# Normalisation junctions of a decoder trunk: one bank emptied ahead of the last third, the last squares summed on TensorE

## The diff under test

The last square of norms 1, 2, 5 and 6 is no longer added by GpSimd; TensorE adds it with a second matmul into the same bank. A small activation loads ScalarE's root table ahead of the last tile's squares. In the first pair of slots ScalarE empties bank 0 after the high halves of the second third, not after the third one's; the first turn of the FFN loop is taken out of the loop for that. The last third's sum of norm 5 is issued inside part (0, 1), ahead of its sixth tile, instead of behind the part.

```diff
@@ -97,7 +97,9 @@
 
 NORMS = [KT, KT, KT, QT, CT, KT, KT]
 SQ_BASE = [NC * sum(NORMS[:i]) for i in range(len(NORMS) + 1)]
-ADD_BASE = [NC * sum(n - 1 for n in NORMS[:i]) for i in range(len(NORMS) + 1)]
+BY_PE = (1, 2, 5, 6)
+ADDS = [n - 2 if i in BY_PE else n - 1 for i, n in enumerate(NORMS)]
+ADD_BASE = [NC * sum(ADDS[:i]) for i in range(len(NORMS) + 1)]
 SS_BANKS = {0: (7, 3, 7), 1: (7, 3, 7), 2: (7, 3, 5), 3: (7, 5, 6), 4: (3, 4, 7), 5: (7, 3, 5), 6: (7, 3, 5)}
 SS_AFTER = {(0, 2): KT, (1, 2): 3 * KT + KT, (4, 2): 9 * KT + QT}
 SAMPLE_NORM = {0: 0, 1: 1, 2: 2, 5: 3}
@@ -172,6 +174,11 @@
 
 def cols(c):
     return slice(c * CW, (c + 1) * CW)
+
+
+def last_at(inst, c):
+
+    return 0 if c == 0 else 1 + (ADD_BASE[inst] + NC * (KT - 3) + c) % 2
 
 
 def one(ap):
@@ -229,6 +236,10 @@
             used[stage] = at + int(np.prod(shape[1:])) * 4 + 31 & ~31
             assert used[stage] <= ARENA, (name, used[stage], ARENA)
             return nc.alloc_sbuf_tensor_at(name, shape, dt, offset=at0 + at)
+
+        def last_square(inst, c):
+
+            return (rs, sq[0], sq[1])[last_at(inst, c)]
 
         b_adaT = vec0[:, 0:96].rearrange("p (l i) -> p l i", l=2)
         gT = vec0[:, 96:128].rearrange("p (s l k) -> p s l k", s=2, l=2)
@@ -409,6 +420,7 @@
         hi_ready, lo_ready = sem("hi_ready"), sem("lo_ready")
         dve_order, pool_order = sem("dve_order"), sem("pool_order")
         turns = sem("turns")
+        table_ready = sem("table_ready")
         x_saved = sem("x_saved")
         x_back = [sem(f"x_back{p}") for p in range(len(X_PARTS))]
 
@@ -740,7 +752,6 @@
                     split(g + m + 2)
                     if m > 0:
                         add_squares(inst, m)
-                add_squares(inst, KT - 1)
                 split(g + KT + 1)
 
             def ffn(l, g0, hi0, after):
@@ -848,6 +859,10 @@
 
                 if k == 0:
                     dst = acc_of[inst][c]
+                elif inst in BY_PE and k == KT - 1:
+                    dst = last_square(inst, c)
+                    if c > 0:
+                        act.wait_ge(acc_ready, ADD_BASE[inst] + NC * (KT - 3) + c + 1)
                 else:
                     j = ADD_BASE[inst] + NC * (k - 1) + c
                     if j >= 2:
@@ -859,9 +874,17 @@
             def model_squares(inst, ready):
 
                 for k in range(KT):
+                    if k == KT - 1:
+                        table(inst)
                     for c in range(NC):
                         ready(k, c)
                         square(inst, k, c, xT[:, k, cols(c)])
+
+            def table(inst):
+
+                act.wait_ge(rs_ready, NC * inst)
+                nc.scalar.activation(rt[:, 0:1], ones[:, 0:1], ACT.Sqrt).then_inc(table_ready, 1)
+                act.wait_ge(table_ready, BY_PE.index(inst) + 1)
 
             def root(inst, c, scale):
 
@@ -884,7 +907,7 @@
                 act.wait_ge(us_ready, SAMPLE_NORM[inst] + 1)
                 nc.scalar.copy(hh[:, :, T:N], us[:]).then_inc(ush_ready, 1)
 
-            def model_norm(inst, ht0, which):
+            def model_norm(inst, ht0, which, first_out):
                 root(inst, 0, 1.0 / D)
                 late = inst == 5
                 for c in range(NC):
@@ -893,6 +916,8 @@
                     model_highs(ht0, which, c)
                     if late and c == 1:
                         root(inst, c + 1, 1.0 / D)
+                    if c == 1:
+                        first_out()
                 sample_highs(inst)
 
             def ada_rows(a, b):
@@ -1054,6 +1079,8 @@
                     if m >= 2:
                         for u in range(2):
                             ada_rows(2 * m + ADA_MIX - 4 + u, u)
+                    if m == KT - 1:
+                        table(1)
                     for c in range(NC):
                         ready(m, c)
                         square(1, m, c, xT[:, m, cols(c)])
@@ -1061,26 +1088,39 @@
             def ffn(l, g0, inst, ht0):
                 if l == 0:
                     act.wait_ge(mod_ready, 3)
-                model_norm(inst, ht0, 2 * l + 1)
+                def gate_out(i, g, m0, c):
+                    act.wait_ge(bank_ready[c], 2 * i + g + 1 + READY0[c])
+                    act.wait_ge(act_ready, m0 + c + 1)
+                    nc.scalar.activation(sil[c][:], bank[c][:, 0:CW], ACT.Silu).then_inc(bank_free[c], 1)
+
+                def first_gate():
+                    gate_out(0, g0, NC * FT * l, 0)
+                    if l == 0:
+                        ada_rows(ADA_LAYER, 0)
+
+                def pair(i, g, f0, with_ada, first=0):
+                    m0 = i * 3 + 3 * (FT * l + f0)
+                    for c in range(first, NC):
+                        gate_out(i, g, m0, c)
+                        if c == 0 and with_ada:
+                            ada_rows(2 * i + 2 * f0 + ADA_LAYER, 0)
+                    if with_ada:
+                        ada_rows(2 * i + 2 * f0 + 1 + ADA_LAYER, 1)
+                    for c in range(NC):
+                        act.wait_ge(act_ready, m0 + c + 1 + NC)
+                        high(one(ahi[:, bass.ds(i, 1), cols(c)]), atmp[c][:], ahi_ready)
+
+                model_norm(inst, ht0, 2 * l + 1, first_gate)
                 g = g0
                 for f0, n in FFN_CHUNKS:
 
-                    act.wait_ge(bank_ready[NC - 1], g + READY0[NC - 1])
                     with_ada = l == 0 and f0 < ADA_LAYER // 2
-                    with nc.scalar.Fori(0, n) as i:
-                        m0 = i * 3 + 3 * (FT * l + f0)
-                        for c in range(NC):
-
-                            act.wait_ge(bank_ready[c], 2 * i + g + 1 + READY0[c])
-                            act.wait_ge(act_ready, m0 + c + 1)
-                            nc.scalar.activation(sil[c][:], bank[c][:, 0:CW], ACT.Silu).then_inc(bank_free[c], 1)
-                            if c == 0 and with_ada:
-                                ada_rows(2 * i + 2 * f0 + ADA_LAYER, 0)
-                        if with_ada:
-                            ada_rows(2 * i + 2 * f0 + 1 + ADA_LAYER, 1)
-                        for c in range(NC):
-                            act.wait_ge(act_ready, m0 + c + 1 + NC)
-                            high(one(ahi[:, bass.ds(i, 1), cols(c)]), atmp[c][:], ahi_ready)
+                    if f0 == 0:
+                        pair(0, g, 0, with_ada, 1)
+                    else:
+                        act.wait_ge(bank_ready[NC - 1], g + READY0[NC - 1])
+                    with nc.scalar.Fori(1 if f0 == 0 else 0, n) as i:
+                        pair(i, g, f0, with_ada)
                     g += 2 * n + KT
                 model_squares(2 if l == 0 else 6, updated(g - KT))
 
@@ -1092,13 +1132,17 @@
 
             def latents():
                 act.wait_ge(mod_ready, 4)
-                model_norm(2, 48, 2)
+                def latent_out(u, c):
+                    act.wait_ge(bank_ready[c], G_LAT + u + 1 + READY0[c])
+                    nc.scalar.copy(craw[:, u, cols(c)], bank[c][:, 0:CW]).then_inc(bank_free[c], 1)
+
+                model_norm(2, 48, 2, lambda: latent_out(0, 0))
                 for u in range(QT + CT):
                     for c in range(NC):
                         if u == QT + CT - 1:
                             root(3, c, 1.0 / (QT * P))
-                        act.wait_ge(bank_ready[c], G_LAT + u + 1 + READY0[c])
-                        nc.scalar.copy(craw[:, u, cols(c)], bank[c][:, 0:CW]).then_inc(bank_free[c], 1)
+                        if u + c > 0:
+                            latent_out(u, c)
                         act.wait_ge(bank_free[c], G_LAT + u + 2)
                         if u < QT:
                             square(3, u, c, craw[:, u, cols(c)])
@@ -1249,6 +1293,8 @@
                     act.dma_start(wow[w][:], w_o[0].rearrange("(h p) (w m) -> p w h m", p=P, m=AW)[:, w]).then_inc(wow_loaded, 16)
                 ready = updated(G_FFN1 - KT)
                 for k in range(KT):
+                    if k == KT - 1:
+                        table(5)
                     for c in range(NC):
                         ready(k, c)
                         square(5, k, c, xT[:, k, c * CW:c * CW + (CW if c < NC - 1 else LASTP)])
@@ -2051,8 +2097,6 @@
                         sums(1, 2)
                     if late_sums == 5 and b == c == 0:
                         sample_residual()
-                    if late_sums == 5 and b == 0 and c == 1:
-                        sums(5, 2)
                     if after:
                         after(b, c)
 
@@ -2061,11 +2105,16 @@
                 for c in range(first, end):
                     if (inst, c) in SS_AFTER:
                         pe.wait_ge(ht_ready, SS_AFTER[inst, c])
-                    pe.wait_ge(acc_ready, ADD_BASE[inst] + NC * (NORMS[inst] - 2) + c + 1)
+                    pe.wait_ge(acc_ready, ADD_BASE[inst] + NC * (ADDS[inst] - 1) + c + 1)
                     if inst == 5 and c == NC - 1:
```

(9 more changed lines are left out.)

## What the kernel has to compute

```python
def modulate(x, g, shift, scale):
    return rmsnorm(x, g) * (1 + scale) + shift        # x * rsqrt(mean(x*x) + EPS) * g
def swiglu(h, w_gu, w_down):
    g, u = jnp.split(h @ w_gu, 2, axis=-1)
    return (jax.nn.silu(g) * u) @ w_down
for l in range(DEPTH):
    hp = modulate(xp, norm_mix[l], mp[0], mp[1])
    ...                                                # layer 0: even mixer; layer 1: latents, attention
    xp = xp + mp[2] * yp
    hp = modulate(xp, norm_ffn[l], mp[3], mp[4])
    xp = xp + mp[5] * swiglu(hp, w_gu[l], w_down[l])
y_prompt = rmsnorm(xp, norm_final)                     # the sample tokens go the same way
```

## Where the time went without the edit

| what | before |
|---|---|
| median of 3 runs | 3162.2 us (3161.6 to 3164.13) |
| the profiled execution, its own time | 3160.57 us |
| span of the profile | 3158.9 us |
| TensorE matmuls busy | 2962.7 us, 94% |
| TensorE on the chain that ended last | 87% |
| VectorE / ScalarE / GpSimd busy | 33% / 20% / 33% |
| granted TensorE clock, mean | 0.975 |

### One profiled run, no edit

One profiled execution on the slowest core, in us unless ns is written; L12 is line 12 of the kernel. 1 busy time (PEld: TensorE's weight loads), 2 busy tenths in 40 slices (PEclk: granted clock), 3 DMA queues, 4 the chain that ended last, 5 costly groups with the idle time before them and its releaser, 6 DMA issues.

```text
span 3158.9 us, 56191 instructions
## 1 busy us (share of the span) xinstructions
PE 2962.7 (94%) x20941; PEld 2663.2 (84%) x20941; DVE 1039.2 (33%) x2202; ACT 647.1 (20%) x1438; POOL 1045.1 (33%) x1072
## 2 busy tenths in 40 slices
PE   5999999879999999999899999999979999999996
PEld 4899998869999999998875757657569999999996
DVE  4667867230010110203344445444450110111114
ACT  4121222131101001012433232322342101000012
POOL 3000002353333334336542323223264434333343
PEclk8999999989999999999989999999999999999998
DMA  7211112543233211112032213131231111111111
GB/s 249 88 42 42 41 45 72 160 125 116 69 103 120 63 50 39 54 41 65 29 98 87 72 59 94 52 89 56 83 101 40 38 55 40 46 47 42 52 41 66
DMA packets 310707, 226.79 MB, mean 72 GB/s; under 512 B 19203, under 2 KB 298614, under 8 KB 310150
## 3 DMA queue, kind: packets, MB, share of 16 engines
q1 hardware_dynamic: 292626, 204.14, 21.3%
q10 hardware_dynamic: 9716, 11.98, 1.1%
q0 software_dynamic: 8192, 8.40, 1.0%
HBM read 212.30 MB, written 12.17 MB: 71 GB/s over the span
## 4 chain that ended last, share of the span: by engine, by line
PE 87%; ACT 5%; issue 2%; DVE 2%; DMA 1%; POOL 1%; SPq 1%; ACTq 0%; DVEq 0%; POOLq 0%; PEldq 0%
PE bank L2020 23%; PE bank L2022 22%; PE bank L2021 22%; PE bank L2523 3%; PE bank L2522 2%; PE bank L2561 2%; PE bank L2466 2%; PE bank L2445 2%; PE bank L2090 1%; ACT htmp L881 1%; ACT hh L880 1%; PE bank L2244 1%; PE bank L2487 1%; PE bank L2216 1%; PE bank L2261 1%
## 5 line engine op out<-in xcount | busy, mean ns | idle before, releaser
L2020 PE MATMUL bank<-hh,whi 128*128 128x344 f32 (+1 forms) x3468 | 1145.7, 330 | 83.3 <-ACT sil L1076 20.8
L2021 PE MATMUL bank<-hl,whi 128*128 128x344 f32 (+1 forms) x3468 | 1120.0, 323 | 0.0
L2022 PE MATMUL bank<-hh,wlo 128*128 128x344 f32 (+1 forms) x3468 | 1119.0, 323 | 0.0
L2020 PEld LDWEIGHTS bank<-hh,whi 128*128 128x128 f32 x3468 | 661.2, 191 | 126.2 <-issue 85.5
L2021 PEld LDWEIGHTS bank<-hl,whi 128*128 128x128 f32 x3468 | 661.4, 191 | 2.4 <-issue 1.2
L2022 PEld LDWEIGHTS bank<-hh,wlo 128*128 128x128 f32 x3468 | 661.1, 191 | 0.6
L680 POOL CAST whi<-wst 128x1024 fp32r<-128x1024 f32 (+4 forms) x222 | 180.8, 814 | 1067.1 <-PE bank L2022 738.6
L682 POOL TENSOR_TENSOR wlo<-wst,whi 128x1024 fp32r<-128x1024 f32 (+4 forms) x222 | 400.4, 1803 | 17.8
L1693 DVE TENSOR_TENSOR atmp<-sil,bank 128x344 f32<-128x344 f32 x132 | 67.7, 513 | 962.9 <-PE bank L2022 948.9
L2020 PE MATMUL bank<-ahi,whi 128*128 128x344 f32 x1056 | 338.3, 320 | 0.0
L2021 PE MATMUL bank<-alo,whi 128*128 128x344 f32 x1056 | 337.4, 320 | 0.0
(11 more groups left out here) (315 smaller groups left out, 3038.0 us busy)
## 6 DMA issues: line engine op xcount, KB each, us to landing
wst<-in_w_gu SPq DMA_DIRECT2D x88, 512.0 KB
adaw<-in_w_ada SPq DMA_DIRECT2D x40, 1024.0 KB, 5.3
pk<-in_cache_ckv SPq DMA_DIRECT2D x256, 128.0 KB, 2.4
wst<-in_w_in_even SPq DMA_DIRECT2D x28, 512.0 KB
wst<-in_w_down SPq DMA_DIRECT2D x32, 384.0 KB
wst<-in_w_down SPq DMA_DIRECT2D x32, 320.0 KB
adae<-in_w_ada SPq DMA_DIRECT2D x4, 2048.0 KB, 15.8
pr<-in_cache_krope POOLq DMA_DIRECT2D x256, 32.0 KB, 2.1
```

The lines of the kernel that those rows point to most:

```text
L2020: mm(out, wh_, xh_, start=start, stop=False)
L2021: mm(out, wh_, xl_, start=False, stop=False)
L2022: return mm(out, wl_, xh_, start=False, stop=stop)
```

## A guess before measuring

TensorE was taken as the limit across the span, standing still for a normalisation at three of the four touched junctions. Terms 9 + 6 + 5 + 1.3 = 21 us gave 3141 us, range 3133 to 3150.

## On the chip

New time over old: 0.9962, so close to no change.

The changed kernel takes 3151.26 us (median of 6 runs, 3144.7 to 3157.57), the kernel before beside it 3163.82 us (6 runs, 3161.6 to 3165.79). The ratio is 0.9962, 95% interval 0.9949 to 0.9975: faster by 12 us (8 to 16). The profiled execution took 3149.85 us, its span is 3148.1 us.

What follows compares the result with a forecast made beforehand.

Steps and rivals of the forecast that it cites:

- the first FFN's term: First FFN junction: with the bank emptied one third earlier, TensorE fills the 7.7 us wait; gives 6 us.
- 2 us aside: Second FFN junction: a cold start of the fourth part may take 2 us back from about 11, leaving 9 us.
- the shorter addition: Two other places, ScalarE in arrears with squares beside a modulation wait: only about 1 us from this and the table.
- The second FFN: Second FFN junction: fourth part about 11 us earlier, less 2 us for a possible cold start; gives 9 us.
- about 11 us earlier: Second FFN junction: start of the fourth part, where TensorE waited from the sum at 2361.5 to 2375.1.
- The latents: Latents junction: the 6.3 us wait filled, together with the earlier root, gives 5 us.
- The end: End of the kernel: the early root table takes 1.28 us off the chain, entered as 1.3 us.
- The strongest way to the other side: Three junctions: last third delayed 1.8 us each, TensorE waits at the fourth part and clocks down; 3168 us with extra matmuls.

## Afterwards

### Why the change gained 12 us, and where the forecast of 21 us went wrong

- **Main cause.** TensorE stood still for 20.8 us in two waits at the FFNs and for 6.3 us at the latents, because ScalarE emptied the first PSUM bank, which the third part writes again, only after it had made the high halves of all three thirds of the columns. With the bank emptied one third earlier TensorE does the third part in that time: its waits for the gate fell to 0.7 us, the latents' wait is gone, and it waits for 3.8, 3.4 and 5.8 us ahead of the fourth part instead. With only the emptying moved, the kernel took 3153.4 against 3165.29 us, ratio 0.9957: the whole gain of the full change (0.9962) within the measurement's uncertainty. By the traces it gave 12.8 of the 15.9 us that the four places gained. With only the root parts (table load, square summed by TensorE, sums moved), it took 3164.47 us, 0.9991. The forecast of 3141 us had this mechanism and the direction right and the size wrong: of its terms for the four places, 9 + 6 + 5 + 1.3 us, the traces show 7.2 + 2.5 + 4.8 + 1.4. The measured 3151.26 us lies just above the range of 3133 to 3150.
- **The step that failed: the first FFN's term, 6 us forecast, 2.5 measured.** With only the emptying moved, the fourth part began 34.1 us after the last update of the residual in place of 40.5, 6.45 us earlier and near the forecast. The load of the Silu table (1.28 us), the gate (0.46) and a copy of modulation rows (0.26), which now stand ahead of the last third's high halves, are in that; the forecast had counted the first two. Two things that it had not counted took the rest. The root came 1.0 us later than before, for the reason in the next point, and the last third's root another 0.6 us, since the second matmul of its sum (0.59 us) is on the chain there. So the fourth part, at 35.7 us, won 4.85 us. And it began at the slow pace, 0.29 us per matmul at a granted clock of 0.50, after an idle time of 3.79 us: 2.35 us. Filling that idle time with useless matmuls gave back 2.35 us, with the start unmoved. The forecast set 2 us aside for this at the second FFN alone. The slow pace is not new, it moved: before, the third part began with it, after its wait of 7.7 us.
- **Missed altogether: what freeing GpSimd sets off.** Without the last additions it splits the next weights earlier, beside VectorE's modulation, on which the root waits. VectorE's small scale operation took 0.97 us before, 1.88 after. With the split held back until the modulation was done it took 0.23 us, and the root came 1.8 us sooner at the first FFN and 1.7 us at the latents. The forecast counted the shorter addition as a gain of about 1 us; the root came 1.0 us later at the first FFN and 0.2 us sooner at the latents. In the kernel before and in the changed one the scale operation at the first FFN ended 0.1 us after the GpSimd instruction that had begun ahead of it, as if held for the whole of that one. The Trainium skill, page "SBUF — State Buffer", section "SBUF: two separate sides", states that a pair of ports which VectorE, in an operation with two SBUF inputs, shares with a GpSimd operation that reads SBUF belongs to whichever starts first for its whole instruction, and that the other is blocked; the trace agrees, with 0.23 us alone and 1.88 us behind the split.
- **The second FFN: 9 us forecast, 7.2 measured.** The last sum moved forward did what was said: its root came 2.6 us sooner (24.0 us after the junction's start, 26.7 before), and 26.6 with the emptying alone. The forecast put the fourth part about 11 us earlier; it came 9.5 us earlier (36.2 us after the junction's start in place of 45.8); with the emptying alone, at 38.8 us, it was 7.0 us. The forecast does not say how its 11 us are made up, so which part of them was off stays open. The 2 us set aside for a slow start of that part were right: 5.1 us of useless matmuls in the 5.8 us wait made the junction 2.1 us shorter. With 2.8 us of them and 3.14 us left idle, the part began at the slow pace again, and the junction was no shorter; it had also begun that part 1.2 us later, through work ahead of the extra matmuls.
- **The latents: 5 us forecast, 4.8 measured.** There the idle time of 3.44 us ahead of the fourth part cost no pace in this profile: no matmul of that part was slow. With the emptying alone, after an idle time of 3.43 us, the slow pace came at the tenth matmul, the part took 5.4 us in place of 3.8, and the junction gained 3.7. With the weight split held back, after 3.45 us, the part began slow and took 5.2 us. Whether a wait of this length costs pace differed between the profiles. The Trainium skill, page "TensorE: Matmul & The Clock Gate", section "What's actually happening", states that the number of slow matmuls at the start of a kernel varies between runs of that kernel. The traces here show the same in the middle of kernels that are alike in this stretch, with first matmuls of 0.40 and of 0.63 us after an idle time of 3.4 us.
- **The end: 1.3 us forecast, 1.4 measured,** and 0.03 with the emptying alone, 1.41 with the root parts alone. The load of the root table, 1.28 us, left the chain.
- **From the parts to the clock on the wall.** The four measured terms sum to 15.9 us, and 21 less 15.9 is the part of the forecast's error that these terms show, 3.5 of it at the first FFN. The timed gain is 12 us, with an interval of 8 to 16, so it holds 15.9. In the pair of profiles the unchanged stretches took 5.2 us more, 3.45 of it in the attention, where nearly the same work took 59 us at a granted clock of 0.88 and 55 us at 0.97. Its length varied from 799 to 809 us over seven profiles of seven kernels, so I take it for chance. But the kernel before has the shortest one, and each kernel was profiled once, so it wasn't ruled out that the change makes such stretches longer; the cause stays open.
- **The strongest way to the other side came true by half.** It said that the table loads and the emptying would delay the last third by 1.8 us at three junctions, that TensorE would then wait at the fourth part and clock down as before, and that the kernel would take 3168 us. The delay was 2.0 us at the first FFN, and TensorE does wait there: its waits for the samples' low halves rose from 4.5 to 17.5 us. But the moved waits are shorter than the old ones (3.8, 3.4 and 5.8 us in place of 7.7, 6.3 and 13.1), and the kernel is faster.

### What to carry to other kernels

When a wait is filled with work that needs no new data, look for the next part that does: here ScalarE's high halves and the samples' chain still set its start, and each operation put ahead of them (table load, gate) moves it back. At the FFN junctions here an idle time of 3.8 or 5.8 us on TensorE was paid twice, the second time in the pace of what followed (1.5 to 2.7 us, by the profile). Work taken off one engine lets its next work start earlier: check what that runs into before counting the relief as a gain.

### What the hardware showed that I had not expected

- A scale operation of 128 by 72 values on VectorE took 0.23 us with GpSimd idle, 0.97 us when an addition of 344 columns on GpSimd had begun 0.02 us ahead of it, and 1.88 us when a subtraction of 1024 columns was under way: it ended 0.1 us after either. In these two cases the loss was what was left of the other engine's instruction.
- How long the slow pace lasted varied: behind the same idle time of 7.7 us at junction 1 the third part took 7.65 us, up to the start of the next, in the kernel before and 6.88 us with the root parts alone.
- Idle times of 3.4 to 3.8 us ahead of the same part were followed by full pace in one case (junction 2, changed kernel) and by the slow pace at once in another (junction 1, 3.79 us, first matmul 0.63 us). With the emptying alone, at junction 1 and also after 3.79 us, it began at full pace, and from the second matmul ran slow (TensorE's chain):

```profile
702.26 0.40 PE bank L2068
702.66 0.28 PE bank L2069
702.94 0.29 PE bank L2070
```
